# Recurrent branch beside the input projection, first merge operand split early, and another order of units in memory attention

## The chip, the cores and the metric

The kernel runs on one core of one Trainium2 chip. The time is what the device takes for one launch, in microseconds (us). The engines of the core run their own instruction streams and wait for each other by semaphores: PE (TensorE, matrix products), DVE (VectorE), ACT (ScalarE), POOL (GpSimd) and SP (SyncE, which here only issues DMAs).

## The reference

One encoder layer for two groups of tokens that share weights: a prompt of 1024 tokens and 8 samples of 16 tokens, together 1152 token columns. Cut to what the change touches:

```python
lru_x, lru_y, swa_p, rw, gl = jnp.split(rmsnorm(x) @ w_in, IN_SPLITS, axis=-1)
# A, the recurrent branch
xc, lru_buf = causal_dwconv(lru_x, lru_buf, lru_conv_w);  xc = xc + lru_conv_b
gates = einsum('btnd,gnde->gbtne', xc in 8 blocks of 64, lru_gate_w) + lru_gate_b
r, i = sigmoid(gates[0]), sigmoid(gates[1])
a = exp(8 * r * log_sigmoid(lam));  mult = sqrt(-expm1(2 * 8 * r * log_sigmoid(lam)))
oA = linear_recurrence(a, mult * i * xc, h0) * gelu(lru_y)
# B, attention in windows of 128 tokens (samples: 64 cached keys and 16 new ones), with a sink column
# C, the delta rule of RWKV-7, token block by token block
merged = sum(sigmoid(gl[n] + b_gate[n]) * (o @ w_branch[n]) for n, o in enumerate((oA, oB, oC)))
x = x + merged @ w_out
# cross attention: 4 heads of 256, 256 memory tokens
p = softmax(einsum('bthd,bmhd->bhtm', q, mk) * 256 ** -0.5);  x = x + (p @ mv) @ w_xo
x = x + conv_ffn(rmsnorm(x))          # then the final rmsnorm
```

All tensors are float32. Products of weights and activations are made as three products of rounded parts: hi by hi, hi by lo, lo by hi.

## The kernel before

The program is a list of stages with a barrier between them. From the trace: the input projection from 0 to 705.4 us, stage_lru to 792.9, stage_rwkv to 1218.0, stage_merge to about 1645.8, stage_cross (memory attention) to 1766.8, and the tail (output projection, feed-forward) to 2755.3.

**Products.** Class Product works through a weight matrix in column tiles of 128, two tiles (slots 0 and 1) to a pair. For each tile ACT rounds the raw weights to hi (split_hi, a CAST, L175), DVE takes lo = raw - hi (split_lo, L180), and PE runs 8 row blocks by 3 passes by 3 chunks of 384 tokens, 72 matmuls of 128x384 (L258), in the order hi·xh, hi·xl, lo·xh. DVE moves the finished banks out (L775), ACT issues the store of the tile to DRAM (L704). The order on ACT and DVE for a pair p is: split (p, 0), take out (p-1, 1), split (p, 1), take out (p, 0). In the input projection there are 26 pairs; windows of the attention branch are worked in beside the later ones ("beside").

**stage_lru.** The recurrent branch reads its 4 row blocks back from DRAM, DVE makes the convolution, PE the gates (24 matmuls of 128x384 in float32, L1037), ACT the sigmoids (L1011), two exponentials or tanh per block (L1016, L1018), the roots (L1021) and the GeLU (L1024), DVE the scan. sample_windows, in the same stage, makes the attention of the 8 samples: scores (L874, weights q_masked, whose 128 columns hold one sample's 16 and zeros), softmax over 8 heads by 81 columns, turned probabilities (L887), weighted sums (L894).

**stage_rwkv** works in rounds, one for each block of 128 tokens. ACT copies the outputs of a round (L1370) and DVE, at its end, multiplies a merge (L1402) and starts the group norm (L1439).

**stage_merge.** For each branch, 8 tiles of w_branch times 4 row blocks of the branch. Before the first product SP loads two weight tiles and the 4 rows of branch 0, ACT rounds them (L1816) and DVE takes the rest (L1820).

**stage_cross** has 10 units: 8 tiles of 128 tokens and 2 groups of samples. Per unit PE makes scores (L2201, groups L2215), turns the probabilities (L2225) and weighs the values (L2235; groups L2246, then L2255). DVE centres the scores of unit t (maximum L2345, difference L2349) and then normalises unit t-1 (sum L2356, product L2358); ACT takes the exponential (L2289) and copies the turned probabilities (L2315).

Of the kernel before, what the change touches and what calls it, by code (L numbers as in the profile page):

```python
# [20 lines left out]
P = 128  # L21
# [94 lines left out]
class Product:  # L116
# [5 lines left out]
    def __init__(self, st, tag, kt, pairs, weights, xh, xl, banks, tc=TC, ntc=NTC, bufs=None, after=None):  # L122
# [3 lines left out]
        self.raw, self.hi, self.lo = bufs or Product.buffers(st, kt, tag)  # L126
        self.arrived = [st.sem(f"{tag}_w_arrived{s}") for s in range(2)]
# [21 lines left out]
    def load_rest(self, eng, beside=None):  # L149
        def pair(p, extra=None):  # L150
            for s in range(2):
                eng.wait_ge(self.rest, p * 2 + (s - 1))
                eng.dma_start(self.raw[s][:, 0:self.kt], self.w(p, s)).then_inc(self.arrived[s], 16)
                if extra:
                    extra(p, s)
        if not beside:
            with eng.Fori(1, self.pairs) as p:
                pair(p)
            return
# [8 lines left out]
    def split_hi(self, act, p, s):  # L168

        act.wait_ge(self.arrived[s], p * 16 + 16)  # L170
        if not (isinstance(p, int) and p == 0):
# [3 lines left out]
        act.copy(self.hi[s][:, 0:self.kt], self.raw[s][:, 0:self.kt]).then_inc(self.rounded, 1)  # L175

    def split_lo(self, dve, p, s):

        dve.wait_ge(self.rounded, p * 2 + (s + 1))
        dve.tensor_tensor(self.lo[s][:, 0:self.kt], self.raw[s][:, 0:self.kt],  # L180
# [6 lines left out]
    def pipeline(self, eng, split, evac, beside=None, next_split=None, unrolled=2):  # L187
# [32 lines left out]
        with eng.Fori(2, beside.shift) as p:  # L220
            pair(p)
# [16 lines left out]
    def products(self, pe, x_rest, by_chunk, beside=None, freed=None, after_row=None, after_tile=None, after_pair=None):  # L238
# [82 lines left out]
        with pe.Fori(1, beside.first) as p:  # L321
# [111 lines left out]
class PromptWindows:  # L433
# [8 lines left out]
    def __init__(self, st, env, io, banks, first):  # L442
        self.st, self.io, self.banks, self.ident = st, io, banks, env["mask"]("ident")
        self.first, self.end = first, first + NCH // 2
# [164 lines left out]
def stage_in_projection(nc, env, io):  # L609

    with Stage(nc, "inproj") as st:
# [24 lines left out]
        part_of = lambda p, part: ("first" if p < R0 else "shifted" if p < R1 else "last") if isinstance(p, int) else part  # L636
        mixed_stored = [st.sem(f"mixed_stored{s}") for s in range(2)]
        after_first = lambda p: not (isinstance(p, int) and p == R0)
        with nc.Block() as block:
# [20 lines left out]
            def _(pool):  # L660
# [5 lines left out]
                for s in range(2):  # L666
                    pool.memset(zp[s][:, 0:1], 0.0).then_inc(S("padding_zero"), 1)

# [12 lines left out]
                with pool.Fori(R0 + 1, R1) as p:  # L681
                    edges(p, 0)
                    edges(p, 1)

            @block.scalar
            def _(act):
# [31 lines left out]
                def evac(p, s, part="first"):  # L718
                    if part_of(p, part) == "shifted" or (isinstance(p, int) and p == s == 0):
                        return  # L720
                    if isinstance(p, int) and p == 0:
                        first_pair()
                        return
# [6 lines left out]
                prod.pipeline(act, prod.split_hi, evac, windows.scalar(act))  # L730
# [5 lines left out]
            def _(dve):  # L736
# [28 lines left out]
                def evac(p, s, part="first"):  # L765
                    if isinstance(p, int) and p == 0:
                        if s:
                            first_pair()
                        return
# [31 lines left out]
                prod.pipeline(dve, prod.split_lo, evac, windows.vector(dve))  # L801

            @block.tensor
            def _(pe):
# [7 lines left out]
                prod.products(pe, S("x_rest"), False, windows, after_pair=sums)  # L812


def sample_windows(st, env, io, banks):
# [3 lines left out]
    q = st.sb("q", [P, 4, NB * NS])  # L819
    k2 = st.sb("k", [P, 2, T - SEQ + P])  # L820
    v = st.sb("v", [P, T - SEQ + P])
    sink = st.sb("sink", [P, NH])
    ob = st.sb("out", [P, 4, NB * NS])
    NK = NS + CH
    kc = st.sb("k_sample", [P, 2, NB, NK])
    vc = st.sb("v_sample", [NK, NB, P])
    qm = st.sb("q_masked", [P, 4, NB, P])
    ss = st.sb("scores_sample", [P, NH, NK + 1])
    sst = st.sb("stat_sample", [P, 3, NH])
    pts = st.sb("probs_t_sample", [NK, NH, P])  # L830
    ident = env["mask"]("ident")
    SC = HD ** -0.5
    zt = io["z"]
    S = lambda n: st.sem("windows_" + n)

    def load(eng):
        eng.dma_start(q[:], zt[Z_Q:Z_K, :, SEQ:T].rearrange("n p t -> p n t")).then_inc(S("qkv_in"), 16)
# [1960 lines left out]
```

## Time and profile before

| | |
|---|---|
| median of 3 runs | 2762.58 us (2759.59 to 2763.5) |
| the profiled execution | 2756.87 us, span 2755.3 us, mean granted TensorE clock 0.958 |
| PE busy | 2518.4 us, 91% |
| DVE busy | 1413.5 us, 51% |
| ACT busy | 662.5 us, 24% |
| POOL busy | 215.9 us, 8% |

A busy time is summed over the span; a wait is written in brackets as [us idle <- what ended it]. PEclk 1.00 means that TensorE ran at its full clock, 0.50 at half of it.

### The profile page before, as it was taken

The numbers are of one execution on the slowest core, as the hardware profiler recorded it, in microseconds if no ns is written. First come the engines' busy times: TensorE is split into PE (matmuls) and PEld (weight loads), VectorE is DVE, ScalarE is ACT, GpSimd is POOL, SyncE is SP. The second block draws the span as 40 slices with busy tenths as digits, with TensorE's granted clock in tenths as the row PEclk, the third lists the DMA queues.
The fourth block names the chain that finished last, engine by engine and source line by source line (L and its number), as shares of the span: only waits on it lengthen the run. The fifth ranks groups of instructions, "written<-read, shape, count | busy, mean of one in ns | idle before, by whom it ended". The sixth has DMA issues, their size and how long they took to land. (4 is left out here: it accounts for less than half of the span.)

```text
span 2755.3 us, 48597 instructions
## 1 busy us (share of the span) xinstructions
PE 2518.4 (91%) x20278; PEld 2426.8 (88%) x20278; DVE 1413.5 (51%) x2163; ACT 662.5 (24%) x889; POOL 215.9 (8%) x382
## 2 busy tenths in 40 slices
PE   8999999999648898949999988699999999999996
PEld 8999999999527787839999986599999999999996
DVE  5224445542667777435755315437655565653256
ACT  4000011110434444323423202313111111112122
POOL 0000000000222333210000000000000000000000
PEclk9999999999759999869999999899999999999998
DMA  4222233321631010026432428411111111133134
GB/s 168 96 81 94 87 105 114 109 99 67 134 132 30 27 30 24 10 100 196 158 117 83 150 81 317 132 46 39 38 55 71 71 48 71 71 110 100 62 97 137
DMA packets 136051, 258.89 MB, mean 94 GB/s; under 512 B 43521, under 2 KB 83249, under 8 KB 133089
## 3 DMA queue, kind: packets, MB, share of 16 engines
q1 hardware_dynamic: 99984, 179.53, 19.8%
q0 software_dynamic: 10464, 43.52, 4.7%
q10 hardware_dynamic: 25472, 33.95, 3.7%
q8 instruction: 101, 1.65, 0.2%
q14 instruction: 30, 0.24, 0.0%
HBM read 190.36 MB, written 67.52 MB: 94 GB/s over the span
## 5 line engine op out<-in xcount | busy, mean ns | idle before, releaser
L258 PE MATMUL tail_bank<-tail_x_hi,tail_w_hi 128*128 128x384 f32 x1494 | 277.2, 338 | 3.9 <-ACT tail_w_hi L175 3.9
L258 PE MATMUL tail_bank<-tail_x_hi,tail_w_lo 128*128 128x384 f32 x1494 | 276.7, 338 | 0.0
L258 PE MATMUL tail_bank<-tail_x_lo,tail_w_hi 128*128 128x384 f32 x1494 | 276.7, 338 | 0.0
L258 PEld LDWEIGHTS tail_bank<-tail_x_hi,tail_w_hi 128*128 128x128 f32 x1494 | 263.6, 188 | 6.1 <-ACT tail_w_hi L175 6.1
L258 PEld LDWEIGHTS tail_bank<-tail_x_lo,tail_w_hi 128*128 128x128 f32 x1494 | 263.9, 188 | 0.0
L258 PEld LDWEIGHTS tail_bank<-tail_x_hi,tail_w_lo 128*128 128x128 f32 x1494 | 263.9, 188 | 0.0
L258 PE MATMUL inproj_bank<-inproj_xh,inproj_win_hi 128*128 128x384 f32 x1200 | 226.3, 340 | 0.0
L258 PE MATMUL inproj_bank<-inproj_xh,inproj_win_lo 128*128 128x384 f32 x1200 | 216.2, 336 | 0.0
L258 PE MATMUL inproj_bank<-inproj_xl,inproj_win_hi 128*128 128x384 f32 x1200 | 216.1, 336 | 0.0
L258 PEld LDWEIGHTS inproj_bank<-inproj_xh,inproj_win_hi 128*128 128x128 f32 x1200 | 207.4, 189 | 3.0 <-issue 2.7
L258 PEld LDWEIGHTS inproj_bank<-inproj_xl,inproj_win_hi 128*128 128x128 f32 x1200 | 208.7, 188 | 0.0
L258 PEld LDWEIGHTS inproj_bank<-inproj_xh,inproj_win_lo 128*128 128x128 f32 x1200 | 208.7, 188 | 0.0
L175 ACT CAST tail_w_hi<-tail_w_raw 128x1024 fp32r<-128x1024 f32 (+2 forms) x100 | 92.6, 926 | 470.9 <-PE tail_bank L258 381.5
L175 ACT CAST inproj_win_hi<-inproj_win_raw 128x1024 fp32r<-128x1024 f32 x52 | 54.7, 1051 | 437.4 <-DVE inproj_z L775 269.8
L2594 DVE TENSOR_TENSOR tail_room<-tail_bank,tail_rs 128x384 f32<-128x384 f32 x132 | 59.5, 506 | 181.8 <-PE tail_bank L258 181.5
L258 PE MATMUL merge_bank<-merge_operands,merge_w_hi 128*128 128x384 f32 x840 | 152.6, 335 | 0.0
L258 PEld LDWEIGHTS merge_bank<-merge_operands,merge_w_hi 128*128 128x128 f32 x840 | 146.2, 188 | 0.1
L180 DVE TENSOR_TENSOR tail_w_lo<-tail_w_raw,tail_w_hi 128x1024 fp32r<-128x1024 f32 (+2 forms) x100 | 106.9, 1069 | 54.6 <-ACT tail_w_hi L175 54.5
L1829 DVE TENSOR_TENSOR xt<-tail_bank,xt 128x384 f32<-128x384 f32 x96 | 47.9, 551 | 166.1 <-PE tail_bank L258 153.6
L775 DVE TENSOR_TENSOR inproj_z<-inproj_bank,inproj_rs 128x384 f32<-128x384 f32 x108 | 53.3, 548 | 152.2 <-PE inproj_bank L258 152.2
L258 PE MATMUL merge_bank<-merge_operands,merge_w_lo 128*128 128x384 f32 x588 | 108.7, 335 | 0.0
L180 DVE TENSOR_TENSOR inproj_win_lo<-inproj_win_raw,inproj_win_hi 128x1024 fp32r<-128x1024 f32 x52 | 63.6, 1223 | 76.1 <-ACT inproj_win_hi L175 76.1
(391 smaller groups left out, 3834.1 us busy)
## 6 DMA issues: line engine op xcount, KB each, us to landing
inproj_win_raw<-in_w_in SPq DMA_DIRECT2D x52, 512.0 KB, 3.4
tail_w_raw<-in_w_up SPq DMA_DIRECT2D x44, 512.0 KB, 4.1
scratch_z<-inproj_z ACTq DMA_DIRECT2D x38, 576.0 KB, 2.8
merge_gate<-scratch_z POOLq DMA_DIRECT2D x24, 576.0 KB, 4.1
scratch_h<-tail_room SPq DMA_DIRECT2D x18, 576.0 KB, 3.1
tail_room<-scratch_h POOLq DMA_DIRECT2D x18, 576.0 KB, 4.5
tail_w_raw<-in_w_down SPq DMA_DIRECT2D x24, 384.0 KB, 3.1
merge_w_raw<-in_w_mem_kv SPq DMA_DIRECT2D x16, 512.0 KB, 3.4
```

Of the source, the lines that this page charges most:

```text
L175: act.copy(self.hi[s][:, 0:self.kt], self.raw[s][:, 0:self.kt]).then_inc(self.rounded, 1)
L180: dve.tensor_tensor(self.lo[s][:, 0:self.kt], self.raw[s][:, 0:self.kt], self.hi[s][:, 0:self.kt].bitcast(F32), ALU.subtract).then_inc(sel ...
L258: mm = pe.matmul(self.bank[s][c][:, 0:self.tc], w[s][:, k, :], x[:, k, c * self.tc:(c + 1) * self.tc], start=(i == 0), stop=(i == len(step ...
L775: dve.tensor_tensor(out[s][:, chunk(c)], prod.bank[s][c][:, 0:TC], rs[:, chunk(c)], ALU.mult).then_inc(prod.used, 1)
L1829: dve.tensor_tensor(row, prod.bank[s][c][:, 0:TC], row, ALU.add).then_inc(prod.used, 1)
L2594: dve.tensor_tensor(u[s][:, 2 + c * TC:2 + c * TC + n], up.bank[s][c][:, 0:n], rs[:, c * TC:c * TC + n], ALU.mult).then_inc(S(f"u{s}"), 1)
```

## The change

stage_lru is gone. Its recurrent branch is now a class RecurrentBranch, called from the input projection. The sample windows stand as a stage of their own. A class FirstBranch loads and splits the first operand of the merge during stage_rwkv. In the memory attention the scores of unit u+2 stand behind the turned probabilities of unit u instead of ahead of them.

In the input projection block j (0 to 3) of the recurrent branch takes part in pair 3+j: its six gate matmuls stand between the products of tile (3+j, 0), the first behind 27 of the 72, the sixth behind the last. On ACT its sigmoids, one Exp, a Tanh and a second Exp (which takes the place of DVE's square a·a) stand behind the store of tile (2+j, 1). Root and GeLU stand behind the next store. POOL loads the rows from DRAM and stores the result.

```diff
     def tensor(self, pe, p, s, k):                  # RecurrentBranch, called behind each weight step k
+        j, n = p - self.FIRST - 1, k - 2             # FIRST = 2
+        if s or not 0 <= j < KM or n < 0:
+            return
+        if n == 0:
+            pe.wait_ge(S("conv"), 2 * (j + 1))
...
+        if 6 * j + n >= 2:
+            pe.wait_ge(S("gate"), 6 * j + n - 1)
+        g, c = divmod(n, NTC)
+        pe.matmul(self.banks[6 + n % 2][:, 0:TC], self.gw[:, g, j], self.xc[:, c * TC:(c + 1) * TC], ...).then_inc(S("gated"), 1)
...
+        for n in range(6):                           # scalar, tile = 2 * p + s = 2 * j + 5
+            act.wait_ge(S("gated"), 6 * j + n + 1)
...
+            act.activation((self.r, self.i)[g][...], self.banks[6 + n % 2][:, 0:TC], ACT.Sigmoid, ...).then_inc(S("gate"), 1)
+        act.activation(self.a, self.r, ACT.Exp, scale=sp[:, 6, j:j + 1]).then_inc(S("a"), 1)
+        act.activation(self.m, self.r, ACT.Tanh, scale=sp[:, 5, j:j + 1]).then_inc(S("tanh"), 1)
+        act.activation(self.r, self.r, ACT.Exp, scale=sp[:, 7, j:j + 1]).then_inc(S("a2"), 1)
...
                     store(p, s)                      # ACT, in the input projection
+                    if isinstance(p, int) and p < R0:    # R0 = 7
+                        lru.scalar(act, 2 * p + s)
-                prod.pipeline(act, prod.split_hi, evac, windows.scalar(act))
+                prod.pipeline(act, prod.split_hi, evac, windows.scalar(act), unrolled=R0)
...
                             dve.tensor_tensor(out[s][:, chunk(c)], prod.bank[s][c][:, 0:TC], rs[:, chunk(c)], ALU.mult)
+                        if isinstance(p, int) and p < R0:
+                            lru.vector(dve, 2 * p + s)   # convolution, square at even tiles; scan at odd ones
```

The sample windows, in the stage that is now theirs: the weights of a score matmul have 32 columns instead of 128, four samples share a bank in four groups of rows, and the scores fill two such groups.

```diff
-    qm = st.sb("q_masked", [P, 4, NB, P])
-    ss = st.sb("scores_sample", [P, NH, NK + 1])
+        qs = st.sb("q_padded", [P, 4, NB, ROWS])          # ROWS = 32
+        ss = st.sb("scores", [P, NG, NH, NK + 1])         # NG = 2
-                mm = pe.matmul(banks[6 + b][...], qm[64 * b:64 * b + 64, h // 2, s, :], kc[...], start=(s == 0), stop=(s == NB - 1))
+                                mm = pe.matmul(banks[(6, 0)[g] + b][j * ROWS:(j + 1) * ROWS, n * NK:(n + 1) * NK], qs[64 * b:64 * b + 64, n, G * g + j, :],
+                                               kc[64 * b:64 * b + 64, 0 if b == h // 4 else 1, G * g + j, :], start=True, stop=True)
```

Early operand and memory attention:

```diff
+class FirstBranch:
+    def load_weights(self, eng):                      # SP, start of stage_rwkv
+        for s in range(2):
+            eng.dma_start(self.raw[s][:], wtile(self.io["w_branch"], KM)(0, s)).then_inc(self.weights_in[s], 16)
+    def load(self, eng, k):                           # SP, rounds 0 to 3
+        if k:
+            eng.wait_ge(self.rest, k)
+        eng.dma_start(self.row[:], self.io["branch"][0, :, k]).then_inc(self.arrived, 16)
+    def scalar(self, act, k):                         # ACT, last of rounds 1 to 4
+        act.wait_ge(self.arrived, 16 * (k + 1))
+        act.copy(self.hi[:, k], self.row[:]).then_inc(self.rounded, 1)
+    def vector(self, dve, k):                         # DVE, last of rounds 1 to 4
+        dve.wait_ge(self.rounded, k + 1)
+        dve.tensor_tensor(self.lo[:, k], self.row[:], self.hi[:, k].bitcast(F32), ALU.subtract).then_inc(self.rest, 1)
...
-                    prods[n].load_first(sp)
-                    if n == 0:
-                        splits[0].load(sp)
+                    if n:
+                        prods[n].load_first(sp)
-                splits[0].scalar(act)
-                splits[0].vector(dve)
...
-                for i in range(NU + 2):               # PE, memory attention
+                def scores(i):
                     if i < NU:
                         (tile_scores if kind(i) == "tile" else group_scores)(i, UNITS[i][1])
-                    u = i - 2
-                    if u < 0:
-                        continue
+                scores(0)
+                scores(1)
+                for u in range(NU):
                     if kind(u - 1) == "group":
                         turn_group(u - 1, UNITS[u - 1][1])
                     turn_probs(u)
+                    scores(u + 2)
                     if kind(u) == "tile":
                         weigh(u)
```

Three places show how the instructions move. The first is ACT in the input projection. Before, a loop body of two weight tiles stands there, with the CAST of the next tile right behind a store:

```order
31 L175 CAST inproj_win_hi<-inproj_win_raw 128x1024 [waits inproj_win_product_ready]
...
33 L704 ISA [waits inproj_win_product_used]
34 L704 DMA scratch_z<-inproj_z 128x1152
35 L172 REGISTER_ALU [waits inproj_win_w_arrived1]
36 L175 CAST inproj_win_hi<-inproj_win_raw 128x1024 [waits inproj_win_product_ready]
...
38 L704 ISA [waits inproj_win_product_used]
39 L704 DMA scratch_z<-inproj_z 128x1152
```

In the changed kernel the same place for block 0 reads:

```order
37 L187 CAST inproj_win_hi<-inproj_win_raw 128x1024 [waits inproj_win_product_ready,inproj_win_w_arrived0]
38 L724 DMA scratch_z<-inproj_z 128x1152 [waits inproj_win_product_used]
39 L1083 ACT_TABLE_LOAD
40 L1083 ACTIVATE inproj_xt<-inproj_bank,vec 128x384 [waits inproj_lru_gated] x6
41 L1088 ACT_TABLE_LOAD [waits inproj_lru_gate]
42 L1088 ACTIVATE inproj_xt<-inproj_xt,inproj_lru_softplus 128x1152 [waits inproj_lru_rate]
43 L1092 ACTIVATE inproj_xt<-inproj_xt,inproj_lru_softplus 128x1152
44 L1093 ACTIVATE inproj_xt<-inproj_xt,inproj_lru_softplus 128x1152
45 L187 CAST inproj_win_hi<-inproj_win_raw 128x1024 [waits inproj_win_product_ready,inproj_win_w_arrived1]
46 L724 DMA scratch_z<-inproj_z 128x1152 [waits inproj_win_product_used]
47 L1072 ACT_TABLE_LOAD
```

Row 45 is the rounding of the weights of tile (3, 1). Six sigmoids, two table loads and three wide functions stand between it and the store ahead of it.

The second is PE in the memory attention, from the turned values on. Before:

```order
869 L2263 MATMUL cross_bank<-masks,mem_kv 128x128 x16
870 L2201 MATMUL cross_bank<-mem_kv,cross_q 128x256 x24
871 L2225 MATMUL cross_bank<-masks,cross_scores 128x128 x8
872 L2235 MATMUL cross_bank<-cross_probs_t,cross_v 128x128 x16
873 L2215 MATMUL cross_bank<-cross_k_sample,cross_q_samples 32x256 x32
874 L2225 MATMUL cross_bank<-masks,cross_scores 128x128 x8
875 L2235 MATMUL cross_bank<-cross_probs_t,cross_v 128x128 x16
876 L2201 MATMUL cross_bank<-mem_kv,cross_q 128x256 x8
```

Now, with L2300 for the scores, L2324 for the turned probabilities and L2334 for the weighted sums:

```order
948 L2362 MATMUL cross_bank<-masks,mem_kv 128x128 x16
949 L2300 MATMUL cross_bank<-mem_kv,cross_q 128x256 x16
950 L2324 MATMUL cross_bank<-masks,cross_scores 128x128 x8
951 L2300 MATMUL cross_bank<-mem_kv,cross_q 128x256 x8
952 L2334 MATMUL cross_bank<-cross_probs_t,cross_v 128x128 x16
953 L2324 MATMUL cross_bank<-masks,cross_scores 128x128 x8
954 L2314 MATMUL cross_bank<-cross_k_sample,cross_q_samples 32x256 x32
955 L2334 MATMUL cross_bank<-cross_probs_t,cross_v 128x128 x16
956 L2324 MATMUL cross_bank<-masks,cross_scores 128x128 x8
```

One scores block has gone from ahead of the turned probabilities to behind them, and the weighted sums stand behind it.

The third is DVE at the end of a round of stage_rwkv, from the last merge to the group norm of the next round. Before:

```order
460 L1528 TENSOR_TENSOR rwkv_B<-rwkv_kk,rwkv_Pi 128x512
461 L1392 TENSOR_TENSOR rwkv_state<-rwkv_bank,rwkv_decay_end 128x256
462 L1402 TENSOR_TENSOR rwkv_TT<-rwkv_bank,rwkv_TT 128x512
463 L1439 TENSOR_REDUCE rwkv_group_norm<-rwkv_o_tok 128x8
464 L1440 SCALAR_TENSOR_TENSOR rwkv_o_tok<-rwkv_group_norm,rwkv_o_tok 128x512
```

Now:

```order
458 L1589 TENSOR_TENSOR rwkv_B<-rwkv_kk,rwkv_Pi 128x512
459 L1453 TENSOR_TENSOR rwkv_state<-rwkv_bank,rwkv_decay_end 128x256
460 L1463 TENSOR_TENSOR rwkv_TT<-rwkv_bank,rwkv_TT 128x512
461 L1882 TENSOR_TENSOR ahead_operands<-ahead_row,ahead_operands 128x1152
462 L1500 TENSOR_REDUCE rwkv_group_norm<-rwkv_o_tok 128x8
463 L1501 SCALAR_TENSOR_TENSOR rwkv_o_tok<-rwkv_group_norm,rwkv_o_tok 128x512
```

Row 461 is new: the subtraction of FirstBranch, which waits for ACT's cast, and the group norm stands behind it.

## Rows read from the trace of the kernel before

**Rows 1.** Windows: stretch, its length, busy us of PE, PEld, DVE, ACT, POOL, clock.

```profile
200.00:400.00 200.00, 200.00 (x1177) 198.00 (x1177) 91.55 (x160) 20.19 (x24) 16.94 (x55) 1.00 0.28 91
700.00:800.00 100.00, 48.73 (x256) 37.21 (x256) 69.86 (x87) 46.30 (x64) 26.27 (x27) 0.61 0.60 131
```

**Rows 2.** Timeline of ACT, 100 to 135 us: start, us, engine, line, operation.

```profile
118.25 1.05 ACT L175 CAST inproj_win_hi<-inproj_win_raw 128x1024 fp32r<-128x1024 f32 x1 [11.12 <-DVE inproj_z L775]
```

**Rows 3.** Timeline of ACT, 734 to 792 us, stage_lru.

```profile
738.21 1.87 ACT L1011 ACTIVATE lru_i<-lru_bank,vec 128x384 f32<-128x384 f32 x3
740.16 1.28 ACT L1016 ACT_TABLE_LOAD   x1
741.45 1.25 ACT L1016 ACTIVATE lru_a<-lru_r,lru_softplus 128x1152 f32<-128x1152 f32 x1
...
743.76 1.24 ACT L1016 ACTIVATE lru_a<-lru_r,lru_softplus 128x1152 f32<-128x1152 f32 x1
```

**Rows 4.** Timeline of PE, 733 to 742 us, gate matmuls.

```profile
732.74 6.72 PE L1037 MATMUL lru_bank<-lru_conv,lru_gate_w 128*128 128x384 f32 x20
```

**Rows 5.** Windows around idle stretches of PE, columns as in rows 1.

```profile
1184.00:1187.00 3.00, 0.00 (x0) 0.00 (x0) 3.00 (x8) 0.00 (x0) 0.00 (x0) 0.92 0.00 0
1187.00:1190.00 3.00, 2.79 (x8) 0.94 (x10) 0.16 (x1) 0.00 (x0) 0.00 (x0) 0.51 0.00 0
...
2461.00:2463.00 2.00, 2.00 (x8) 2.00 (x7) 2.00 (x4) 0.80 (x1) 0.00 (x0) 0.50 0.72 187
```

**Rows 6.** Timeline of stage_lru with the sample windows, 704 to 779 us.

```profile
740.13 19.87 PE L874 MATMUL lru_bank<-lru_k_sample,lru_q_masked 64*128 64x80 f32 x128 [0.67 <-ACT lru_i L1011]
...
770.49 0.83 DVE L925 TENSOR_TENSOR lru_scores_sample<-lru_scores_sample,lru_stat_sample 128x648 f32<-128x648 f32 x1
```

**Rows 7.** DMAs issued in 700 to 735 us: KB each, us to landing.

```profile
lru_k_sample<-in_swa_k SPq DMA_DIRECT2D x1, 512.0 KB, 8.9
```

**Rows 8.** Timeline of the end of stage_lru, 779 to 793 us.

```profile
780.76 1.07 PE L887 MATMUL lru_bank<-masks,lru_scores_sample 128*80 128x128 f32 x4 [0.67 <-ACT lru_probs_t_sample L908]
...
782.50 5.83 PE L894 MATMUL lru_bank<-lru_probs_t_sample,lru_v_sample 80*64 80x32 f32 x64 [0.67 <-ACT lru_probs_t_sample L908]
...
792.87 0.40 SPq L1169 DMA_DIRECT2D rwkv_z<-scratch_z  x1
```

**Rows 9.** Timeline of DVE, 964 to 976 us, end of a round.

```profile
969.58 0.69 DVE L1402 TENSOR_TENSOR rwkv_TT<-rwkv_bank,rwkv_TT 128x512 f32<-128x512 f32 x1 [3.30 <-PE rwkv_bank L1536]
971.34 0.69 DVE L1439 TENSOR_REDUCE rwkv_group_norm<-rwkv_o_tok 128x8 f32<-128x512 f32 x1 [1.06 <-ACT rwkv_o_tok L1370]
```

**Rows 10.** Timeline of the start of stage_merge, 1216 to 1239 us.

```profile
1218.00 0.82 SPq L147 DMA_DIRECT2D merge_w_raw<-in_w_branch  x2
...
1229.62 0.66 PE L279 MATMUL merge_bank<-merge_operands,merge_w_hi 128*128 128x384 f32 x1 [22.61 <-DVE merge_operands L1820]
...
1233.35 1.15 ACT L1816 CAST merge_operands<-merge_branch 128x1152 fp32r<-128x1152 f32 x1 [2.52 <-DMA merge_branch<-scratch_branch]
...
1234.53 1.36 DVE L1820 TENSOR_TENSOR merge_operands<-merge_branch,merge_operands 128x1152 fp32r<-128x1152 f32 x1 [2.32 <-ACT merge_operands L1816]
...
1238.09 1.20 PE L258 MATMUL merge_bank<-merge_operands,merge_w_hi 128*128 128x384 f32 x6
```

**Rows 11.** Timeline of stage_cross, 1689 to 1712 us.

```profile
1691.91 1.04 PE L2225 MATMUL cross_bank<-masks,cross_scores 128*128 128x128 f32 x8
1692.18 1.29 DVE L2345 TENSOR_REDUCE cross_stat<-cross_bank 128x2 f32<-128x512 f32 x2 [4.04 <-PE cross_bank L2201]
...
1694.11 3.84 PE L2235 MATMUL cross_bank<-cross_probs_t,cross_v 128*128 128x128 f32 x32 [1.16 <-ACT cross_probs_t L2315]
...
1694.90 1.21 DVE L2356 TENSOR_REDUCE cross_stat<-cross_scores 128x4 f32<-128x1024 f32 x1
...
1697.78 3.62 PE L2201 MATMUL cross_bank<-mem_kv,cross_q 128*128 128x256 f32 x16
...
1701.24 1.04 PE L2225 MATMUL cross_bank<-masks,cross_scores 128*128 128x128 f32 x8
```

More of the change, by code:

```diff
@@ L156, in load_rest @@
         if not beside:
-            with eng.Fori(1, self.pairs) as p:
+            first = 2 if self.first_raw else 1
+            for p in range(1, first):
+                pair(p)
+            with eng.Fori(first, self.pairs) as p:
                 pair(p)
@@ L219, in pipeline @@
             return
-        with eng.Fori(2, beside.shift) as p:
-            pair(p)
+        if unrolled < beside.shift:
+            with eng.Fori(unrolled, beside.shift) as p:
+                pair(p)
         pair(beside.shift)
@@ L320, in products @@
             return
-        with pe.Fori(1, beside.first) as p:
+        for p in range(1, beside.shift):
+            tile(p, 0, True, early)
+            tile(p, 1, True)
+        with pe.Fori(beside.shift, beside.first) as p:
             tile(p, 0, True)
@@ L1013, in _ @@
-                act.wait_ge(S("rate"), 1)
-                act.wait_ge(S("gate"), 6 * KM)
-                for ct in range(KM):
-                    act.activation(a[:, ct], r[:, ct], ACT.Exp, scale=sp[:, 6, ct:ct + 1]).then_inc(S("a"), 1)
-                    act.activation(m[:, ct], r[:, ct], ACT.Tanh, scale=sp[:, 5, ct:ct + 1]).then_inc(S("tanh"), 1)
-                for ct in range(KM):
-                    act.wait_ge(S("square"), ct + 1)
-                    act.activation(r[:, ct], m[:, ct], ACT.Sqrt).then_inc(S("mult"), 1)
@@ L1022, in _ @@
[L1022 to L1040 removed]
+                act.wait_ge(S("cache_in"), 32)
@@ new lines, in _ @@
+                for n in range(2):
+                    act.wait_ge(S("v_turned"), n + 1)
+                    act.copy(vc[0:NS, 4 * n:4 * n + 4, :], banks[2 + n][0:NS, :].rearrange("p (s d) -> p s d", s=4)).then_inc(S("v_copied"), 1)
+                act.wait_ge(S("centred"), 1)
+                act.activation(ss[:], ss[:], ACT.Exp).then_inc(S("exp"), 1)
+                for n in range(4):
+                    act.wait_ge(S("probs_turned"), n + 1)
+                    act.copy(pts[:, n // 2, (n % 2) * 4:(n % 2) * 4 + 4], banks[2 + n][0:NK, :].rearrange("p (n t) -> p n t", n=4)).then_inc(S("probs_t"), 1)
@@ L1191, in _ @@
                         load_z(u + 2)
+                    if 0 <= r < KM:
+                        env["ahead"].load(eng, r)
                     if is_tile(n):
@@ L2713, in hybrid_stream_step @@
                "sample_rows": masks[:, MR + 2 * KM * P:MW]}
-        for stage in (stage_in_projection, stage_lru, stage_rwkv):
-            stage(nc, env, io)
+        stage_in_projection(nc, env, io)
+        stage_sample_windows(nc, env, io)
+        env["ahead"] = FirstBranch(nc, io)
+        stage_rwkv(nc, env, io)
         env["xt"] = sb("xt", [P, KD, T])
```

530 lines of the change are left out of this document (289 added, 241 removed).

## The prediction

> **What bounds the kernel now.** I read the page first: PE is busy 91% of the span, so time can be won only where PE idles, and any work added where it doesn't is paid in full. The windows by stage show which place is which. From 200 to 400 us, in the input projection, PE has no idle time at all at full clock [rows 1], while from 700 to 800 us, mostly stage_lru, it is busy 48.7 of 100 us at clock 0.61. The timelines then give the price of each operation. The change takes work out of the stage where PE idles and puts it into the stage where PE is full.
>
> **In-projection, gate matmuls.** 20 matmul records took 6.72 us [rows 4]. The last one's own length counts about 0.5, so records start (6.72 - 0.5) / 19 = 0.33 us apart, and one float32 gate matmul is two records, 0.66 us. Six for each of four blocks are 24 matmuls: 24 x 0.66 = 15.7 us. Nothing hides them, since PE has no gap there [rows 1].
>
> **In-projection, a new wait.** Before, ACT's CAST of the next weight tile runs right after a store, at 118.25 us, after 11 us of idle [rows 2]: it is about a tile (72 matmuls, some 12 us) ahead of its use. In the changed order the CAST of tile (3+j, 1) stands behind six sigmoids, and the sixth gate matmul stands behind the last product of tile (3+j, 0). PE's next instruction is a product that needs this CAST. So four times PE is idle for what ACT does after the last gate matmul. By [rows 3]: about 0.2 us until the result is seen, one sigmoid of 0.58 (three take 1.87 there), a table load with the step to the Exp of 741.45 - 740.08 = 1.37, three wide functions at a spacing of 1.15, together 3.5 (two of them start at 741.45 and 743.76 with one between), and a CAST of 1.05 [rows 2] with a start of 0.1. The sum is 6.8 us, four times is 27.2 us. Queued behind the CAST on ACT are the store of tile (3+j, 0), root and GeLU; they end some 9 us after the CAST, inside the 12 us of the tile, so I cost them at nothing. If that cover fails, the next CAST is late by the difference, up to 3 us each time. The DVE work (convolution about 6.3 us, square 1.4, scan and its products 6) has about 19 us per pair of 25 and is covered as well. POOL's queue has waits for stored rows and for the convolution, with a full pair to spare.
>
> On the table switch the trace shows 1.37 us from the end of the last sigmoid to the start of the Exp [rows 3]. The Trainium skill (ScalarE: Activation LUTs, What ACT_TABLE_LOAD costs) says that each switch to another set costs a load of about 1.28 us and a drain of about 1.38, 2.66 in all. By the row the stall is 6.8 us, by the page it would be 8.1, which is 5 us more over four blocks; the case's trace agrees with the load alone.
>
> **In-projection, the clock.** After an idle stretch PE runs at a lower level. The 3 us of no matmuls before 1187 us were followed by 3 us at clock 0.51, half of full clock [rows 5]; after about 17 us of idle at 2459 us it was still at 0.50 in 2461 to 2463, some 4 us in all. At half clock half the time is lost: 1.5 to 2 us for each restart. I take 1.7 x 4 = 6.8; the low end is nothing, the high end 10. The first stage thus grows by 15.7 + 27.2 + 6.8 = 49.7 us. A larger PE program (unrolled) could add instruction fetch; PE is already fed without a gap where its code is long, so I take nothing and leave a few us in the range.
>
> **stage_lru replaced.** It took from 705.37 to 792.87, 87.5 us [its end is in rows 8]. What remains are the sample windows, a chain of its own. Loads: the cached keys landed 8.9 us after issue [rows 7], with 2 us of issues ahead, 11. Scores: before, 64 products (128 records) in 19.87 us [rows 6]. Now each uses 32 columns of weights and lands in one of four groups of rows, so it can take between a quarter, 5, and the same, 19.9; I take 10, nearer the low end because four groups can overlap, but PE comes in cold. Reading them out and centring: four reads of 0.5 with two covered, and maximum and difference over 1296 columns, each twice the 0.83 of 648 columns [rows 6], 4.1. Exponential 1.35 (0.74 before), sum, reciprocal and product 3.3, by the same doubling. Turning: four batches of 1.07 [rows 8], copies of 0.6 partly beside them, 5.0. Weighted sums 5.8 [rows 8]. Output 0.5. From there to the next stage 3.75 as before (the last product ends at 788.33 [rows 8], two copies and an issue follow). The sum is 44.8, a gain of 42.7 us, between 32 and 52.
>
> **stage_rwkv.** The stage is a cycle of DVE and latencies. After the last merge (969.58, 0.69 long) DVE waits for ACT's copies until 971.34 [rows 9]. Now the subtraction stands there and waits for a cast that stands behind the same copies: cast 1.15, subtraction 1.36 [rows 10]. The group norm starts at about 973.85 instead of 971.34, and one later gap of 0.6 takes up some of it: 1.9 x 4 rounds = 7.6 us. The low end is 3 (DVE catches up in later gaps), the high end the full 2.5 x 4 = 10.
>
> **stage_merge.** From 1218.00 to the first product at 1229.62, and to the first product of tile (0, 1) at 1238.09 [rows 10]. The weights and rows are there now; two casts of 0.6 and a subtraction are left, first product at about 1219.5. The first tile of 24 row products takes 4 us at half clock and 4 at full, so tile (0, 1) starts at about 1227.6. The gain is 10.4, between 9 and 12.
>
> **stage_cross.** A unit takes 1701.24 - 1691.91 = 9.33 us, of which PE waits 1.16 for ACT's copy of the turned probabilities before it weighs (1694.11) [rows 11]. The new order puts the next scores into that wait. But turning unit u+1 needs its normalised probabilities, DVE centres unit u+2 before it normalises u+1, and the scores of u+2 now start only after the turning of u. The cycle is turning 0.87, scores until the first maximum 3.73 (they start at 1697.78 and take 3.62 [rows 11]), centring 2.72 (from 1692.18 to 1694.90 [rows 11]), normalising 2.69 (three operations from 1694.90 to 1697.59) and 0.13 to PE: 10.14 us a unit. PE's own work is only 8.1 of it, so PE now waits for DVE. The last turned tile comes 5.2 us later than before over the units, and 5.6 us of idle before the first turning brings another spell at half clock, 1.7: together +6.9. Bounds for this reading are +4 and +9.
>
> **Sum.** 49.7 - 42.7 + 7.6 - 10.4 + 6.9 = +11.1 us. From the profiled execution's 2756.87 that makes 2768.0; the median of the runs shown is 5.7 above that execution, so the median after is 2762.58 + 11.1 = 2773.7. The tail is unchanged.
>
> **The rivals.**
> Faster: the cross cycle doesn't close on DVE. Speaks for it: the wait of 1.16 is real and stands in nearly every unit. Against it: DVE's order has not changed, and centring and normalising are 5.4 us in a row. It decides at a chain under 8.1 + 1.16 us a unit. The term would be up to -10.4 instead of +6.9: 2773.7 - 17.3 = 2756.4. Chance 0.12.
> No change: the sample windows are shorter, with scores at 5 and loads at 6, because SP's queue is empty now where it held the rows of the recurrent branch. 10 us less: 2763.7. For it: the 8.9 us were measured in a crowded queue. Against: it was one of the longest loads of that queue, and nothing in the trace shows it alone. Chance 0.18.
> Slower still: root and GeLU delay the next CAST as well, or a switch costs what the page says, 5 us more. The first cover gone is 3 x 4 = 12 us: 2786. Chance 0.12. By the page's drain alone it would be 2778.9, inside the range.
> That the change doesn't do what it says is the cross case itself: scores stand where it says, but the time isn't won; this is in the forecast, which has 0.58.
>
> **How the numbers follow.** A difference of under 0.2%, 5.5 us, can't be told from none here, so faster is below 2757.1 and slower above 2768.1. The forecast's own spread is about 8 us, mostly from windows (10), stalls and clock (7) and stage_rwkv (3). A quarter of it and most of the second rival lie within 0.2%, the first rival lies at its edge. Faster 0.13, same 0.22, slower 0.65. The range 2757 to 2790 takes in all four cases but the far ends.
>
> **What would show it.** In the profile after: four idle stretches of PE of about 6.8 us in the first stage, each ended by ACT's CAST, with a clock near 0.5 behind them; a first stage of about 755 us; sample windows of about 45; the subtraction in stage_rwkv waiting for ACT in four rounds; first merge product 1.5 us into its stage; in stage_cross a period near 10.1 with PE waiting for DVE's product. No stall in the first stage, or a cross period under 9.3, would prove me wrong.

## The result, and the profile after

The changed kernel takes 2773.97 us in the median of 14 runs (2765.13 to 2784.07). The kernel before takes 2762.37 us (2758.66 to 2768.46, 14 runs). The ratio is 1.0046 with a 95% interval of 1.0036 to 1.0057: slower by about half a percent. The profiled execution has a span of 2767.7 us against 2755.3, so +12.4 us have to be found.

The view of windows, cut at the stage borders, is the one to read first. Columns: stretch, its length, then busy us (and instructions) of PE, PEld, DVE, ACT and POOL, PE's clock, DMA share, GB/s. The changed kernel:

```profile
0.00:755.08 755.08, 711.90 (x4134) 689.45 (x4134) 334.90 (x581) 160.52 (x194) 56.47 (x110) 0.98 0.33 105
755.08:787.28 32.20, 11.21 (x216) 9.12 (x216) 9.42 (x13) 4.66 (x7) 2.03 (x4) 0.55 0.34 90
787.28:1231.17 443.89, 350.95 (x7436) 308.15 (x7436) 271.89 (x425) 170.46 (x312) 109.76 (x97) 0.87 0.14 44
1231.17:1649.25 418.08, 402.28 (x2408) 400.37 (x2408) 200.62 (x286) 123.26 (x128) 17.56 (x33) 0.98 0.39 130
1649.25:1776.60 127.35, 92.07 (x752) 77.22 (x752) 52.67 (x80) 36.05 (x59) 2.95 (x9) 0.92 0.56 207
1776.60:2767.70 991.10, 949.12 (x5340) 943.04 (x5340) 533.16 (x778) 186.75 (x201) 42.22 (x155) 0.98 0.23 78
```

Beside the lengths before, taken at the same borders (the first DMA or memset of the next stage):

| stage | before | after | difference | forecast |
|---|---|---|---|---|
| input projection | 705.4 | 755.1 | +49.7 | +49.7 |
| stage_lru, then sample windows | 87.5 | 32.2 | -55.3 | -42.7 |
| stage_rwkv | 425.1 | 443.9 | +18.8 | +7.6 |
| stage_merge | 427.8 | 418.1 | -9.7 | -10.4 |
| stage_cross | 121.0 | 127.4 | +6.3 | +6.9 |
| tail | 988.5 | 991.1 | +2.6 | 0 |
| span | 2755.3 | 2767.7 | +12.4 | +11.1 |

PE's busy total hardly moved (2517.5 us after, 2518.4 before), but it is not the same work: 37.5 us less in the sample windows' place, 23.6 more in the input projection, and 12.6 more in stage_rwkv (350.95 against 338.33) for the same 7436 instructions. The last is a lower clock, 0.87 against 0.91.

**Input projection.** The timeline of PE in the changed kernel has four starts behind a wait between 80 and 260 us, with 6.52, 6.46, 6.47 and 6.46 us of idle time, 25.9 in all. Two of them (columns: start, us, engine, line, operation, and in brackets the idle time before it and what ended it):

```profile
114.16 6.05 PE L272 MATMUL inproj_bank<-inproj_xh,inproj_win_hi 128*128 128x384 f32 x24 [6.52 <-ACT inproj_win_hi L187]
...
151.36 6.21 PE L272 MATMUL inproj_bank<-inproj_xh,inproj_win_hi 128*128 128x384 f32 x24 [6.46 <-ACT inproj_win_hi L187]
```

ACT's CAST ends each of them. Its timeline before 114.16 us is the chain of the forecast, to be read against [rows 2, 3]:

```profile
107.68 0.58 ACT L1083 ACTIVATE inproj_xt<-inproj_bank,vec 128x384 f32<-128x384 f32 x1 [1.62 <-PE inproj_bank L1055]
108.33 1.28 ACT L1088 ACT_TABLE_LOAD   x1
109.63 1.26 ACT L1088 ACTIVATE inproj_xt<-inproj_xt,inproj_lru_softplus 128x1152 f32<-128x1152 f32 x1
...
111.94 1.24 ACT L1093 ACTIVATE inproj_xt<-inproj_xt,inproj_lru_softplus 128x1152 f32<-128x1152 f32 x1
113.08 1.03 ACT L187 CAST inproj_win_hi<-inproj_win_raw 128x1024 fp32r<-128x1024 f32 x1
```

One sigmoid, a table load, three wide functions (the middle one left out), the CAST. From 107.68 to 114.11 it is 6.4 us, where I had 6.8. The windows behind it show PE at half clock, as after the idle stretch of [rows 5]:

```profile
114.00:116.00 2.00, 1.84 (x6) 1.84 (x7) 1.86 (x3) 0.11 (x1) 0.00 (x0) 0.50 0.33 70
116.00:118.00 2.00, 2.00 (x9) 2.00 (x8) 2.00 (x4) 0.83 (x1) 0.00 (x0) 0.57 0.76 184
```

**Sample windows.** The score matmuls and the weighted sums on PE, to be read against [rows 6, 8]:

```profile
764.21 2.40 PE L909 MATMUL windows_bank<-windows_k_sample,windows_q_padded 64*32 64x80 f32 x128 [2.67 <-DMA windows_v_sample<-in_swa_v]
...
779.88 3.30 PE L923 MATMUL windows_bank<-windows_probs_t,windows_v_sample 80*64 80x32 f32 x64 [0.67 <-ACT windows_probs_t L937]
```

128 records in 2.40 us, where the same number took 19.87. PE's clock was 0.50 in that stretch and 1.00 in that of the weighted sums.

**stage_rwkv.** DVE at the end of the same round as in [rows 9], and then PE after the end of an earlier such round:

```profile
973.04 0.69 DVE L1463 TENSOR_TENSOR rwkv_TT<-rwkv_bank,rwkv_TT 128x512 f32<-128x512 f32 x1 [3.37 <-PE rwkv_bank L1599]
975.84 1.36 DVE L1882 TENSOR_TENSOR ahead_operands<-ahead_row,ahead_operands 128x1152 fp32r<-128x1152 f32 x1 [2.10 <-ACT ahead_operands L1878]
977.11 0.68 DVE L1500 TENSOR_REDUCE rwkv_group_norm<-rwkv_o_tok 128x8 f32<-128x512 f32 x1
```

The wait of PE had been there before, half as long:

```profile
898.77 1.15 PE L1536 MATMUL rwkv_bank<-masks,rwkv_TT 64*64 64x64 f32 x32 [1.52 <-DVE rwkv_TT L1409]
```

Now:

```profile
897.64 1.15 PE L1599 MATMUL rwkv_bank<-masks,rwkv_TT 64*64 64x64 f32 x32 [3.11 <-DVE rwkv_TT L1470]
```

The window behind it:

```profile
899.00:902.00 3.00, 3.00 (x49) 2.88 (x48) 1.72 (x3) 0.92 (x2) 0.00 (x0) 0.56 0.00 0
```

The group norm starts 977.11 - 973.04 = 4.07 us after the last merge, where it was 1.76 [rows 9]. PE then idles 3.11 us, where it idled 1.52, and runs at 0.56 in the window shown, where it ran at 1.00 in the 10 us behind each of the four old waits.

**stage_merge** starts at 1231.17 us, its first product stands at 1232.58 and the first product of tile (0, 1) at 1241.09, 9.9 us into the stage instead of 20.1 [rows 10]:

```profile
1232.58 0.69 PE L293 MATMUL merge_bank<-ahead_operands,merge_w_hi 128*128 128x384 f32 x1 [12.39 <-DVE merge_w_lo L193]
```

**stage_cross**, the same unit as in [rows 11]:

```profile
1696.09 1.09 PE L2324 MATMUL cross_bank<-masks,cross_scores 128*128 128x128 f32 x8 [1.83 <-DVE cross_scores L2458]
...
1700.74 1.29 DVE L2445 TENSOR_REDUCE cross_stat<-cross_bank 128x2 f32<-128x512 f32 x2 [4.71 <-PE cross_bank L2300]
...
1704.93 1.23 DVE L2458 TENSOR_TENSOR cross_scores<-cross_scores,cross_stat 128x1024 f32<-128x1024 f32 x1
...
1706.21 1.09 PE L2324 MATMUL cross_bank<-masks,cross_scores 128*128 128x128 f32 x8 [2.00 <-DVE cross_scores L2458]
```

A unit is 1706.21 - 1696.09 = 10.12 us, and turning now waits 2.00 us for DVE's product, which ends at 1706.16.

### The profile page after: what moved, and what is told of

It reads as the page before. It is cut to its first block and busy times, and to the rows that moved or that the text cites. A ratio compares the mean times of both kernels' runs of the same rounds, so it can differ in the third digit from the quotient of the medians.

```text
span 2767.7 us, 48505 instructions
## 1 busy us (share of the span) xinstructions
PE 2517.5 (91%) x20286; PEld 2427.3 (88%) x20286; DVE 1402.7 (51%) x2163; ACT 681.7 (25%) x901; POOL 231.0 (8%) x407
## 3 DMA queue, kind: packets, MB, share of 16 engines
q1 hardware_dynamic: 84768, 171.79, 18.8%
## 5 line engine op out<-in xcount | busy, mean ns | idle before, releaser
L272 PE MATMUL inproj_bank<-inproj_xh,inproj_win_hi 128*128 128x384 f32 x1200 | 233.9, 348 | 25.9 <-ACT inproj_win_hi L187 25.9
L272 PEld LDWEIGHTS inproj_bank<-inproj_xh,inproj_win_hi 128*128 128x128 f32 x1200 | 214.3, 195 | 31.4 <-ACT inproj_win_hi L187 28.4
L272 PE MATMUL merge_bank<-merge_operands,merge_w_hi 128*128 128x384 f32 x504 | 92.0, 334 | 0.0
L187 ACT CAST merge_w_hi<-merge_w_raw 128x1024 fp32r<-128x1024 f32 (+1 forms) x54 | 47.2, 874 | 173.3 <-PE merge_bank L272 124.8
L272 PEld LDWEIGHTS merge_bank<-merge_operands,merge_w_hi 128*128 128x128 f32 x504 | 87.8, 188 | 0.1
```

What stands on the lines that cost most here:

```text
L187: act.copy(self.hi[s][:, 0:self.kt], raw[s][:, 0:self.kt]).then_inc(self.rounded, 1)
L272: mm = pe.matmul(self.bank[s][c][:, 0:self.tc], w[s][:, k, :], x[:, k, c * self.tc:(c + 1) * self.tc], start=(i == 0), stop=(i == len(step ...
```

## The experiments

Each of them edits the changed kernel, so their total is to be read against 2774 us and their stages against the table above. The ratios are to the kernel before. A table behind the last experiment has the stages that differ between executions of the same code.

### e1_cast_first: the rounding ahead of the recurrent work

```diff
                     store(p, s)
-                    if isinstance(p, int) and p < R0:
-                        lru.scalar(act, 2 * p + s)
-                prod.pipeline(act, prod.split_hi, evac, windows.scalar(act), unrolled=R0)
+                    if isinstance(p, int) and p == 1 and s == 0:
+                        lru.scalar(act, 2)
+
+                def split(eng, p, s):
+                    prod.split_hi(eng, p, s)
+                    if isinstance(p, int):
+                        tile = 2 * (p - 1) + s
+                        if 4 <= tile < 2 * R0:
+                            lru.scalar(act, tile)
+                prod.pipeline(act, split, evac, windows.scalar(act), unrolled=R0)
```

> The changed kernel with one reordering on ACT: in the input projection the sigmoids and exponentials of block j stand behind the CAST of tile (3+j, 1), root and GeLU behind the CAST of the tile after. My theory: PE's four waits of 6.5 us (25.9 in all) and the spells at half clock behind them (49.7 - 25.9 - 15.7 = 8.1) go, the gate matmuls stay. First stage 755.1 - 34 = 721 us, total 34 below the changed kernel, about 2740, which is 22 faster than the kernel before. Rival: the wait only moves, since ACT now finishes the block 5 us later and the next CAST or DVE's square comes late; then the first stage stays above 740 and PE waits at the start of tile (4+j, 0).

Measured: 2744.82 us, ratio 0.9924 (0.9906 to 0.9941). The first stage takes 720.3 us. PE has no start with a wait from 80 to 260 us, and its clock is full across the same place:

```profile
104.00:112.00 8.00, 8.00 (x44) 7.47 (x44) 1.49 (x3) 5.44 (x6) 4.28 (x4) 1.00 0.21 80
```

ACT now rounds a tile ahead (the CAST of tile (3, 1) at 92.38 us), and still finishes block 0 in time:

```profile
92.38 1.05 ACT L187 CAST inproj_win_hi<-inproj_win_raw 128x1024 fp32r<-128x1024 f32 x1 [11.42 <-DVE inproj_z L806]
...
107.06 0.58 ACT L1090 ACTIVATE inproj_xt<-inproj_bank,vec 128x384 f32<-128x384 f32 x1 [1.62 <-PE inproj_bank L1062]
...
112.47 1.04 ACT L187 CAST inproj_win_hi<-inproj_win_raw 128x1024 fp32r<-128x1024 f32 x1
...
117.30 1.17 ACT L1081 ACTIVATE inproj_lru_gate_branch<-inproj_lru_gate_branch 128x1152 f32<-128x1152 f32 x1
```

So my theory holds for this stage: 755.1 - 720.3 = 34.8 us, of which the four waits are 25.9 and the rest, 8.9, the clock behind them. PE's busy time says the same: it fell by 9.0 us in the stage, from 711.9 to 702.9, for the same 4134 records. What stays, 720.3 - 705.4 = 14.9 us, is the price of 24 gate matmuls, 0.62 each. The median fell by 29 instead of 34, and the span of the profiled execution by 21.7. Two stages that the edit does not touch took the difference: stage_rwkv 452.2 us instead of 443.9, and stage_cross 132.0 instead of 127.4:

```profile
1623.11:1755.13 132.02, 96.60 (x752) 80.97 (x752) 52.72 (x80) 36.04 (x59) 2.95 (x9) 0.89 0.54 199
```

Its instructions are those of the changed kernel, but PE's clock is 0.89 and not 0.92, and PE is busy 4.5 us longer.

### e2_cast_mid: a short wait instead of a long one

```diff
+                def split(eng, p, s):
+                    prod.split_hi(eng, p, s)
+                    if isinstance(p, int) and s:
+                        lru.rates(act, 2 * (p - 1) + s)
-                prod.pipeline(act, prod.split_hi, evac, windows.scalar(act), unrolled=R0)
+                prod.pipeline(act, split, evac, windows.scalar(act), unrolled=R0)
...
                            bias=self.V("lru_gate_b", g * KM + j)).then_inc(S("gate"), 1)
+
+    def rates(self, act, tile):     # Exp, Tanh, Exp, which stood behind the sigmoids
...
```

> The changed kernel with the CAST of tile (3+j, 1) between the six sigmoids and the three wide functions. This shortens PE's wait instead of removing it: 0.2 + 0.6 + 1.05 = 1.9 us instead of 6.5. It tells the clock's part apart. If a short idle stretch costs no clock, the first stage is 705.4 + 15.7 + 4 x 1.9 = 728.7 us and the clock reads 1.00 behind each wait. If any wait brings the spell at half clock, it is 728.7 + 8 = 737.

Measured: 2748.59 us, ratio 0.9952 (0.9935 to 0.9969); first stage 727.6 us. The wait of PE, and the window that begins with it:

```profile
108.38 4.44 PE L272 MATMUL inproj_bank<-inproj_xh,inproj_win_hi 128*128 128x384 f32 x24 [1.61 <-ACT inproj_win_hi L187]
```

```profile
108.00:111.00 3.00, 2.62 (x15) 2.62 (x16) 2.64 (x1) 2.97 (x4) 3.00 (x3) 1.00 0.00 0
```

Four waits of 1.61 us, and the clock at 1.00 in the 3 us behind each: here an idle stretch of 1.6 us costs only itself, and one of 6.5 (the changed kernel) 2.2 more.

### e3_ahead_early and e8_cast_only_early: where the early operand is made

e3 moves both parts, e8 only the one on ACT:

```diff
+                    if 1 <= r <= KM:
+                        env["ahead"].scalar(act, r - 1)       # e3 and e8, ACT
                     if nl > 4:
                         copy_y(t, 4)
...
+                    if 1 <= r <= KM:
+                        env["ahead"].vector(dve, r - 1)       # e3 alone, DVE
                     if nl > 4:
                         merge(t, 4)
-                    if 1 <= r <= KM:
-                        env["ahead"].vector(dve, r - 1)
```

ACT's call goes from its old place, behind the output copies, in the same way.

> The changed kernel with the cast of the early operand on ACT put ahead of the fifth copy of Y, and its subtraction on DVE ahead of the last merge, where DVE idles 3.4 us in each round. My theory: the 3.1 us per round are a wait chained behind ACT's output copies. They go, the round takes 38.7 us again, stage_rwkv falls from 443.9 by 12 to 432 and the total by 12. Rival: DVE or the row's transfer is the bound and work is work wherever it stands, then the round stays at 41 or more and the stage above 440.

Measured: 2756.57 us, ratio 0.998 (0.997 to 0.999). stage_rwkv takes 427.8 us, 16 less and not 12. The subtraction lies in DVE's idle time:

```profile
967.33 1.98 DVE L1882 TENSOR_TENSOR ahead_operands<-ahead_row,ahead_operands 128x1152 fp32r<-128x1152 f32 x1
970.71 0.69 DVE L1463 TENSOR_TENSOR rwkv_TT<-rwkv_bank,rwkv_TT 128x512 f32<-128x512 f32 x1 [1.41 <-PE rwkv_bank L1599]
972.46 0.69 DVE L1500 TENSOR_REDUCE rwkv_group_norm<-rwkv_o_tok 128x8 f32<-128x512 f32 x1 [1.06 <-ACT rwkv_o_tok L1431]
```

> The changed kernel with only ACT's cast of the early operand put ahead of the fifth copy of Y; DVE's subtraction stays behind the last merge. This tells DVE's work from DVE's wait. DVE waits 1.06 us for the output copies there anyway, so the 1.36 us of work should cost 0.3 us a round: 39.0 us instead of 41.8, stage_rwkv about 430. If the work itself is what costs, the round is 40.1 or more and the stage above 435.

Measured: 2758.31 us, ratio 0.9986 (0.9976 to 0.9995). stage_rwkv takes 427.7 us, the same as in e3. The subtraction stands in its old place, without a wait:

```profile
969.03 0.69 DVE L1463 TENSOR_TENSOR rwkv_TT<-rwkv_bank,rwkv_TT 128x512 f32<-128x512 f32 x1 [3.30 <-PE rwkv_bank L1599]
969.64 1.35 DVE L1882 TENSOR_TENSOR ahead_operands<-ahead_row,ahead_operands 128x1152 fp32r<-128x1152 f32 x1
970.90 0.68 DVE L1500 TENSOR_REDUCE rwkv_group_norm<-rwkv_o_tok 128x8 f32<-128x512 f32 x1
```

The distances between the group norms of the four rounds say the same. Before: 38.69, 38.70, 38.99, 38.69 us. Changed: 41.75, 41.82, 41.81, 40.60. e3: 38.69, 40.14, 38.75, 38.69. e8: 38.69, 40.14, 38.74, 38.57. So DVE's work is free even where it stands; what costs time is its wait for ACT's cast, and the clock of PE behind that wait.

Not all of the 16 us lie in these rounds. They hold 9.7, and 3.9 lie ahead of the first group norm, among them its own delay of 2.3. A late round, some 120 us behind the last early operand, took 29.92 us in the changed kernel and 25.77 in e3, with PE's clock at 0.72 and 0.77 in the two windows of 10 us from 1137.28. It took 25.77 in e2, e4 and e6 as well, which keep the wait, so these runs do not show that its 4.2 us are a price of the wait. In its other rounds e3 gives 1.7 back.

The clock behind the same wait differs from one execution to the next. In the 10 us behind the four waits of 3.1 us it was 0.83, 0.83, 0.83 and 0.70 in the changed kernel's profile, and 0.66, 0.54, 0.56 and 0.55 in that of e1. The second wait in each:

```profile
939.39:949.39 10.00, 10.00 (x223) 9.41 (x225) 6.58 (x10) 2.42 (x4) 3.86 (x3) 0.83 0.09 28
```

```profile
905.85:915.85 10.00, 10.00 (x160) 9.66 (x160) 4.51 (x7) 1.79 (x3) 3.40 (x3) 0.54 0.09 28
```

In e1 the four distances are 43.28, 44.69, 44.16 and 41.94. In e3 and e8 PE waits 1.52 us there, as before. The clock in the 10 us behind three of the four waits is 1.00, and behind the second, in the round of 40.14, it is 0.83.

### e4_dve_order, e5_old_cross, e6_old_cross_dve: the order in memory attention

```diff
                 for t in range(NU + 1):              # e4 and e6, DVE
-                    if t < NU:
-                        centre(t)
                     if t:
                         normalise(t - 1)
+                    if t < NU:
+                        centre(t)
...
                 for u in range(NU):                  # e5 and e6, PE
+                    scores(u + 2)
                     if kind(u - 1) == "group":
                         turn_group(u - 1, UNITS[u - 1][1])
                     turn_probs(u)
-                    scores(u + 2)
```

> The changed kernel with DVE's order in the memory attention turned: normalise unit t-1 first, then centre unit t. My theory: the cycle was turning, scores, centring, normalising on one chain; with the order turned it is broken, PE becomes the bound with 8.1 to 8.4 us a unit instead of 10.1, stage_cross falls from 127.4 to about 113, total 14 less. Rival: ACT's copies and exponentials keep the unit at 9.3 as in the kernel before, stage_cross 121, total 6 less.

Measured: 2753.34 us, ratio 0.9968 (0.9955 to 0.9981), stage_cross 111.0 us. No wait stands before the three operations of this unit on PE, which is the bound now, at 7.9 to 8.2 us a tile unit:

```profile
1696.94 1.04 PE L2324 MATMUL cross_bank<-masks,cross_scores 128*128 128x128 f32 x8
...
1697.81 3.62 PE L2300 MATMUL cross_bank<-mem_kv,cross_q 128*128 128x256 f32 x16
...
1701.36 3.66 PE L2345 MATMUL cross_bank<-cross_v_sample,cross_probs_t 128*32 128x256 f32 x64
```

> The changed kernel with PE's old order in the memory attention (scores of u+2 ahead of the turned probabilities of u). My theory: this undoes the whole of that term; a unit takes 9.33 us again, stage_cross 121 us instead of 127.4, total 6 less than the changed kernel. Rival: the 127 us come from a late or slow start of the stage, and the order is worth nothing; then stage_cross stays at 127.

Measured: 2763.46 us, ratio 1.0004 (0.9993 to 1.0016), stage_cross 121.2 us. The old wait is back, at a period of 1705.98 - 1696.65 = 9.33 us:

```profile
1696.65 1.04 PE L2324 MATMUL cross_bank<-masks,cross_scores 128*128 128x128 f32 x8
...
1698.85 3.84 PE L2334 MATMUL cross_bank<-cross_probs_t,cross_v 128*128 128x128 f32 x32 [1.16 <-ACT cross_probs_t L2415]
...
1705.98 1.04 PE L2324 MATMUL cross_bank<-masks,cross_scores 128*128 128x128 f32 x8
```

> The changed kernel with PE's old order and DVE's turned order (normalise t-1, then centre t). With e4 and e5 the fourth corner. My theory: DVE was not the bound under the old PE order, PE's wait of 1.16 us for ACT's copy was; the unit stays at 9.3 and stage_cross at 121. Rival: DVE's order alone makes the gain of e4, then stage_cross is near 111 here too.

Measured: one run of 2759.82 us, stage_cross 121.2 us. The four corners are: both old 121.2 (e5), DVE's order alone 121.2 (e6), PE's order alone 127.4 (the changed kernel; 126.9 to 132.4 in five executions), both new 111.0 (e4; 114.1 in e7). The corners stand further apart than the executions of one corner. Neither order is good or bad by itself. PE's new order removes its wait only if DVE no longer stands in the same chain.

### e7_all: the three edits together

> The changed kernel with the three reorderings together: CAST first in the input projection, early operand ahead of the last merge in stage_rwkv, DVE normalising ahead of centring in the memory attention. They lie in three stages, so the gains should add: stages of 720, 32, 428, 418, 111 and 990 us are 2700, a total of about 2705, 2.1% below the kernel before. If they share a cause (the clock, for one), the sum is less: 2720 or more.

Measured: 2702.89 us (2699.22 to 2708.31, 5 runs), ratio 0.9786 (0.9771 to 0.9801): 2.1% below the kernel before and 2.6% below the changed one, where about 2705 was expected. The first three stages and the memory attention:

```profile
0.00:721.53 721.53, 704.15 (x4134) 683.09 (x4134) 335.00 (x581) 160.95 (x194) 59.72 (x109) 1.00 0.35 110
721.53:756.12 34.59, 13.74 (x216) 11.62 (x216) 9.42 (x13) 4.66 (x7) 2.04 (x5) 0.50 0.31 84
756.12:1180.96 424.84, 338.24 (x7436) 295.87 (x7436) 276.78 (x425) 170.47 (x312) 110.61 (x97) 0.91 0.14 46
...
1598.82:1712.90 114.08, 93.91 (x752) 79.59 (x752) 53.58 (x80) 35.94 (x59) 2.95 (x9) 0.89 0.62 231
```

They add: 721.5, 34.6, 424.8 and 114.1 us, near what each edit gave alone. stage_cross is 3.1 us longer than in e4, at a clock of 0.89 and not 0.93.

The stages that differ between executions, in us, from every profile, borders as in the first table:

| execution | sample windows | stage_rwkv | stage_cross |
|---|---|---|---|
| before | | 425.1 | 121.0 |
| changed | 32.2 | 443.9 | 127.4 |
| e1 | 32.1 | 452.2 | 132.0 |
| e2 | 35.3 | 441.2 | 132.4 |
| e3 | 34.6 | 427.8 (no wait) | 126.9 |
| e4 | 32.5 | 442.8 | 111.0 (both new) |
| e5 | 34.3 | 442.0 | 121.2 (both old) |
| e6 | 34.6 | 438.1 | 121.2 (DVE's alone) |
| e7 | 34.6 | 424.8 (no wait) | 114.1 (both new) |
| e8 | 34.5 | 427.7 (no wait) | 131.8 |

stage_rwkv takes 438.1 to 452.2 us with the wait (443.4 in the mean of six) and 424.8 to 427.8 without it (426.8 in the mean of three). PE's new order alone gives 126.9 to 132.4 us. In e1, e2 and e8, the long ones, the turned probabilities of the first unit start 26.4 to 26.9 us into the stage, where they start at 24.4 and 24.8 in e3 and the changed kernel. The clock in the 10 us behind them is 0.70 or 0.71 there, and 0.84 and 0.82 here. The cycle of 10.1 us is the same in all five. What sets the clock at the start of the stage is open.

## Why the prediction was right, point by point

**The total** of 2773.7 us met a median of 2773.97, and the profiled 2768.0 met 2769.33. This is closer than the steps deserve, and luck: two of them were off by more than 11 us and cancelled. The rival of shorter sample windows, which was to bring the total to 2763.7, came true in its own stage, and the longer stage_rwkv took the gain back.

**Gate matmuls**, 15.7 us: right, 14.9 by e1.

**The new wait**, 27.2 us: right in mechanism and nearly in size, 25.9. The cover that I gave to root and GeLU holds: PE waits in no other place up to 260 us. On the table switch the changed kernel shows 109.63 - 108.26 = 1.37 us from the end of the sigmoid to the start of the Exp in block 0, as [rows 3] had it, and 1.31 or 1.32 in the three others. The Trainium skill (ScalarE: Activation LUTs, What ACT_TABLE_LOAD costs) gives 2.66 us for a switch; the measurement decides, and the rival built on it falls.

**The clock** behind the waits, 6.8 us: measured 8.9, a term a little too small. In e2 the short wait brings no such spell. I misread one of the two rows behind the price: what PE idled ahead of the second window of [rows 5] was not about 17 us but 4.45:

```profile
2459.23 3.83 PE L258 MATMUL tail_bank<-tail_h_hi,tail_w_hi 128*128 128x384 f32 x12 [4.45 <-ACT tail_w_hi L175]
```

So a wait shorter than the forecast 6.8 us was followed by some 4 us at half clock already in the kernel before.

**Sample windows**, -42.7: the direction was right, the size 12.6 us too small, and outside my own bounds for the whole term (32 to 52 of gain). The scores are the step that failed. I had bounded them below by a quarter of the old time, because four groups of rows can be worked at once. They took an eighth, 2.4 us instead of 10. Why is open. The two halves of 64 rows change after every four products now, and changed after every eight before; the loads of weights (PEld), busy 19.7 us before for 128 columns, are busy 2.1 for 32. No run tells the two apart. The loads from DRAM were shorter too (the cached keys landed 5.0 us after issue, not 8.9; the scores start 9.1 us into the stage, not 11), and the weighted sums took 3.3 us, not 5.8, at a clock of 1.00 where it was 0.50 before. The last belongs to this execution: in e2, e3 and e5 to e8 the same sums took 5.8 us, and the whole stage 34.3 to 35.3.

**stage_rwkv**, +7.6: the mechanism was right (the subtraction waits behind ACT's copies) and the delay of the group norm too, 2.3 us against the 2.5 that I took before the gap. The step that failed was to let a later gap give back 0.6 and to leave out PE's clock. The round grew by 3.1 us, and the stage by 18.8, where my high end was 10. I had priced the clock behind the waits of the first stage and not behind these, though the first window of [rows 5] is from this very stage: 3.36 us of idle, then 0.51. Of the 18.8, the four delays of the group norm are 9.2 (2.31 each), the clock behind PE's waits some 4.0, a later return of the clock at the start of the stage 2.9, and the rounds behind the last early operand 2.7 net. The last two are not shown to come from the change: e5, with the same code, lost nothing at the start, and e2, e4 and e6 lack the long late round. By e3, e8 and e7 the stage is about 16 us shorter in the mean without the wait.

**stage_merge**, -10.4: right, at -9.7.

**stage_cross**, +6.9: the cycle was right, forecast at 10.14 us and measured at 10.12, and the stage by +6.3 in this execution. In e1, e2 and e8 the same code took 10.8 to 11.4 us more than before, beyond my bound of +9, so the size owes something to the execution that was profiled. In e1 the 4.7 us more lie ahead of the first turning (1.9), in the two units behind it (1.2) and behind the last turned tile unit (1.6); I had priced one spell at half clock, 1.7 us. The rival that the cycle doesn't close on DVE is refuted by the 2.00 us that PE waits for DVE's product, and by e4, which opens the cycle there and has no such wait.

**The tail**, 0: it grew by 2.6 us, and by 1.3 to 3.0 in every version that was run. In the changed kernel ACT waits 3.65 us for the fourth row of the output projection, where it waited 2.32 before. Why that transfer is later is open.

## What to carry to other kernels

When work goes beside a full engine, look at what its last step stands in front of, on the helper engine too: here four casts, 1 us each, behind 5 us of somebody else's functions cost 35 us, and calling them first left no wait. Two orders that belong to one cycle have to be changed together; each alone gave nothing or a loss. And look behind each new wait of PE at the clock, in every stage: here four waits of 1.6 us left it alone, and so did most of those of 1.5, while each wait of 3.1 or 6.5 us was followed by a spell at half of it (1.2 GHz instead of 2.4). Such a spell differs between executions of the same code, so one profile of a stage is not enough for a term of a few us.

## What the runs showed of the hardware

- Score products with 32 columns of weights, spread over four groups of rows and two halves of 64 rows, went 8.3 times as fast as those with 128 columns in one group (128 records in 2.40 us instead of 19.87), both mostly at half clock (0.50, and 0.57 before). The number of columns and the spread over groups changed together.
- stage_rwkv took 438.1 to 452.2 us in six executions with a wait of 3.1 us of PE in four rounds, and 424.8 to 427.8 in three without it. In the 10 us behind the four waits the clock was 0.70 to 0.83 in one profile and 0.54 to 0.66 in another, with the same instructions there: such a wait costs a different time in each execution.
- A switch of ACT's function tables, from the end of the last Sigmoid to the start of the Exp, took 1.31 to 1.37 us in four blocks.
